# Matrix memory of layer one: the second group of sums is split between the scores on TensorE, and the heads' roots become powers on GpSimd

## The diff under test

TensorE's second group of sums (the backward blocks 0 to 2) becomes three, of 6, 5 and 4 products, which stand before the scores 2, 3 and 4; the tops of the next head move behind score 4. `summed` is still raised three times per head, after the first group, after the last of the three, and after the last group. ScalarE keeps the four squares, now into a tile `squares` of its own, and raises `squared`; the two activations behind them go. GpSimd gets `root(h)`: it waits for `squared`, computes the mean plus epsilon, and raises it to the power -0.5 with a second instruction. `root(h - 2)` stands in GpSimd's loop directly behind the staging of head h, and the root of head 6 behind the loop. The products, their order within a sum, and all other lists stay.

```diff
@@ GpSimd
+            def root(h):
+                pool.wait_ge(squared.sem, squared.base + h + 1)
+                pool.wait_ge(staged.sem, staged.base + min(h + 3, HEADS))
+                chain.step(nc.gpsimd.tensor_scalar(ss[:], squares[:], 1.0 / P, EPS, ALU.mult, ALU.add))
+                chain.sync()
+                nc.gpsimd.tensor_tensor(ss[:], ss[:], exponent[:], ALU.pow).then_inc(rooted.sem, 1)
+                pool.wait_ge(rooted.sem, rooted.base + h + 1)
+
+            chain.step(nc.gpsimd.memset(exponent[:], -0.5))
+            chain.sync()
...
                 nc.gpsimd.tensor_tensor(kS[o, b, :], kT[r, h // 2, :], kS[r, b, :].bitcast(F32),
                                         ALU.subtract).then_inc(staged.sem, 1)
+                if h >= 2:
+                    root(h - 2)
+            root(HEADS - 2)
@@ TensorE
+            GROUPS = (((0, 0), (0, 1), (0, 2)), ((1, 0),), ((1, 1),), ((1, 2),), ((0, 3), (1, 3)))
...
-                        pe.wait_ge(added.sem, added.base + 4 * h - (1 if n == 1 else 0))
-                for d, t in (((0, 0), (0, 1), (0, 2)), ((1, 0), (1, 1), (1, 2)), ((0, 3), (1, 3)))[n]:
+                        pe.wait_ge(added.sem, added.base + 4 * h - (1 if n <= 3 else 0))
+                for d, t in GROUPS[n]:
...
-                mm.then_inc(summed.sem, 1)
+                if n in (0, 3, 4):
+                    mm.then_inc(summed.sem, 1)
...
                 if one_back:
                     weighted_sums(h - 1, 0)
+                    weighted_sums(h - 1, 1)
                 if now:
                     score(h, 2)
                 if one_back:
-                    weighted_sums(h - 1, 1)
+                    weighted_sums(h - 1, 2)
                 if now:
                     score(h, 3)
+                if one_back:
+                    weighted_sums(h - 1, 3)
+                if now:
+                    score(h, 4)
                 if h + 1 < HEADS:
                     spread_tops(h + 1)
                 if now:
-                    score(h, 4)
                     score(h, 5)
                 if one_back:
-                    weighted_sums(h - 1, 2)
+                    weighted_sums(h - 1, 4)
@@ ScalarE
-            def root(h):
+            def square(h):
                 chain = Chain(act, K.act_chain)
                 for t in range(4):
                     act.wait_ge(added.sem, added.base + 4 * h + t + 1)
-                    chain.step(nc.scalar.activation(junk[:], hs(t), ACT.Square, accum_out=ss[:, t:t + 1]))
-                    chain.sync()
-                chain.step(nc.scalar.activation(ss[:], ss[:], ACT.Ln, bias=K.eps[:], scale=1.0 / P))
-                chain.sync()
-                nc.scalar.activation(ss[:], ss[:], ACT.Exp, scale=-0.5).then_inc(rooted.sem, 1)
+                    if t > 0:
+                        chain.sync()
+                    op = nc.scalar.activation(junk[:], hs(t), ACT.Square, accum_out=squares[:, t:t + 1])
+                    if t < 3:
+                        chain.step(op)
+                op.then_inc(squared.sem, 1)
                 chain.close()
...
                 if back:
-                    root(h - 1)
+                    square(h - 1)
```

More of the change, by code:

```diff
@@ L3089, in mlstm_stage @@
     out_ready, staged = K.tail_lat, K.pool_a
+    squared = K.act_d
     order = [4, 5, 0, 1, 2, 3]
@@ L3111, in mlstm_stage @@
         den, ss = sb("den", [P, 2, 4]), sb("ss", [P, 4])
+        squares, exponent = sb("squares", [P, 4]), sb("exponent", [P, 4])
         causal = sb("causal", [P, 2, P])
@@ L3370, in mlstm_stage @@
     for c, n in ((spread, HEADS), (scored, JOBS * HEADS), (summed, 3 * HEADS), (turned, HEADS - 1),
-                 (weighed, JOBS * HEADS), (rooted, HEADS - 1), (first_read, 4 * HEADS - 4), (mixed, JOBS * HEADS),
+                 (weighed, JOBS * HEADS), (rooted, HEADS - 1), (squared, HEADS - 1), (first_read, 4 * HEADS - 4), (mixed, JOBS * HEADS),
                  (den_ready, HEADS - 1), (added, 4 * HEADS - 4), (normed, HEADS - 1), (diag_ready, HEADS),
```

## What the kernel has to compute

```
s   = einsum('bhtd,bhsd->bhts', qc, kc) * exp(logw - m_t[..., None])
num = w_inter[..., None] * einsum('bhvd,bhtd->bhtv', C, qc) + einsum('bhts,bhsv->bhtv', s, vc)
den = w_inter * einsum('bhd,bhtd->bht', n, qc) + sum(s, axis=-1)
h   = num / maximum(abs(den), exp(-m_t))[..., None]
```

```
h = rmsnorm(hf + rev(hb), out_g)        # y * rsqrt(mean(y * y) + 1e-6) * out_g
out = (h * sigmoid(o)) @ w_out
```

## Where the time went without the edit

| | |
|---|---|
| median of three runs | 2772.27 us (2771.08 to 2772.74) |
| span of the profiled execution, first to last instruction | 2769.5 us |
| median less span | 2.8 us |
| the stage, its first instruction to the start of the next stage | 1357.9 to 1487.8 us |
| mean granted TensorE clock | 0.986 of 2.4 GHz |

### Its profile

One profiled execution on the slowest core, in us unless ns is written; L12 is line 12 of the kernel. 1 busy time (PEld: TensorE's weight loads), 2 busy tenths in 40 slices (PEclk: granted clock), 3 DMA queues, 4 the chain that ended last, 5 costly groups with the idle time before them and its releaser, 6 DMA issues. The chain is left out here.

```text
span 2769.5 us, 32464 instructions
## 1 busy us (share of the span) xinstructions
PE 2652.5 (96%) x13424; PEld 2170.3 (78%) x13424; DVE 1522.4 (55%) x2050; ACT 916.3 (33%) x1224; POOL 326.8 (12%) x193
## 2 busy tenths in 40 slices
PE   7998999999999999999888999999999899999998
PEld 5876666688888888888777888888686678888887
DVE  6327899884329536471376543444789833433332
ACT  4332434323212212352275332332333622322221
POOL 2111223000000000000240000000240643000000
PEclk9999999999999999999999999999999999999999
DMA  7011001331125424122001223222120222222321
GB/s 278 22 54 52 31 32 45 132 144 74 62 76 201 149 80 172 46 92 92 18 1 55 83 83 110 99 74 100 61 86 14 81 102 92 76 97 93 106 83 62
DMA packets 37037, 236.10 MB, mean 85 GB/s; under 512 B 4128, under 2 KB 5152, under 8 KB 13216
## 3 DMA queue, kind: packets, MB, share of 16 engines
q1 hardware_dynamic: 36896, 234.11, 23.5%
HBM read 231.99 MB, written 2.10 MB: 85 GB/s over the span
## 5 line engine op out<-in xcount | busy, mean ns | idle before, releaser
L371 PE MATMUL pair<-h_high,w_high 128*128 128x512 f32 x1984 | 715.6, 369 | 6.2 <-POOLq L3897 2.2
L372 PE MATMUL pair<-h_low,w_high 128*128 128x512 f32 x1984 | 711.9, 367 | 0.0
L377 PE MATMUL pair<-h_high,w_low 128*128 128x512 f32 x1984 | 444.5, 366 | 0.7 <-POOL w_low L325 0.7
L325 DVE TENSOR_TENSOR w_low<-ring,w_high 128x2048 fp32r<-128x2048 f32 (+5 forms) x164 | 342.2, 2092 | 180.5 <-ACT w_high L303 172.8
L371 PEld LDWEIGHTS pair<-h_high,w_high 128*128 128x128 f32 x1984 | 374.7, 189 | 72.2 <-issue 5.8
L372 PEld LDWEIGHTS pair<-h_low,w_high 128*128 128x128 f32 x1984 | 375.4, 189 | 64.0 <-issue 1.4
L377 PEld LDWEIGHTS pair<-h_high,w_low 128*128 128x128 f32 x1984 | 346.2, 189 | 62.9 <-POOL w_low L325 1.2
L303 ACT ACTIVATE w_high<-ring 128x2048 fp32r<-128x2048 f32 (+4 forms) x166 | 288.0, 1736 | 304.1 <-PE pair L377 204.0
L371 PE MATMUL pair<-high,w_high 128*128 128x512 f32 (+1 forms) x704 | 249.3, 364 | 0.8 <-DVE low L1305 0.8
L372 PE MATMUL pair<-low,w_high 128*128 128x512 f32 (+1 forms) x704 | 249.3, 364 | 0.0
L313 POOL CAST w_high<-ring 128x1024 fp32r<-128x1024 f32 x25 | 30.6, 1251 | 1288.8 <-DVE coef L726 704.6
(11 more groups left out here) (477 smaller groups left out, 4054.1 us busy)
## 6 DMA issues: line engine op xcount, KB each, us to landing
ring<-in_w_up SPq DMA_DIRECT2D x66, 1024.0 KB, 4.8
ring<-in_w_ada SPq DMA_DIRECT2D x32, 1024.0 KB, 4.9
ring<-in_w_down SPq DMA_DIRECT2D x32, 704.0 KB, 3.9
ring<-in_w_ada0r SPq DMA_DIRECT2D x16, 1024.0 KB, 4.8
ring<-in_w_merge_b SPq DMA_DIRECT2D x14, 1024.0 KB, 4.8
ring<-in_w_down SPq DMA_DIRECT2D x8, 1024.0 KB, 4.7
ring<-in_w_att_in SPq DMA_DIRECT2D x6, 1024.0 KB, 4.8
ring<-in_w_heads SPq DMA_DIRECT2D x6, 1024.0 KB, 4.8
```

The source lines that it names most:

```text
L325: (on or self.nc.vector).tensor_tensor(self.w_low[:, n % 2, 0:floats], self.ring[:, chunk % RING, 0:floats], self.w_high[:, n % 2, 0:float ...
L371: self.nc.tensor.matmul(out[:, a:e], w_high[:, k, at], high[:, k, a:e], start=k == 0, stop=False)
L372: self.nc.tensor.matmul(out[:, a:e], w_high[:, k, at], low[:, k, a:e], start=False, stop=False)
L377: mm = self.nc.tensor.matmul(out[:, a:e], w_low[:, k, at], high[:, k, a:e], start=False, stop=k == kt - 1)
```

## Measured

Change in run time: +0.29%.

| | before | changed |
|---|---|---|
| median | 2771.91 us (2766.38 to 2774.62, 10 runs) | 2779.37 us (2776.63 to 2780.51, 10 runs) |
| span of the profiled execution | 2769.5 us | 2777.5 us |
| stage, first tops to the next stage's first filler | 1358.45 to 1487.82 = 129.37 us | 1355.85 to 1496.46 = 140.61 us |

The ratio is 1.0029, with a 95% interval of 1.0021 to 1.0037: slower, by 7.5 us in the medians. The forecast was 2779.8 us.

The account below looks back on a forecast made before the run. TensorE, busy 96%, would be bound by GpSimd's late staging every second turn: +2.1 us from that chain plus 5.4 of slow clock gives +7.5, on the median of 2772.27 2779.8 us, range 2773 to 2788.

Parts of the forecast that it names:

- part 4: GpSimd's list: the root's wait for squares delays the next staging; TensorE idles about 5 us before heads 3, 5, 7.
- Rival 1: GpSimd's staging isn't late; turns 1 to 7 each save 1.5 us, 2762 us, faster; chance 5%.
- R: Time of the root on GpSimd, multiply-add, power and semaphore steps; taken as 0.75 us, between 0.4 and 2.3.
- rival 3: The power on GpSimd is dear, R of 2.5 to 4 us; 2785 to 2790 us, slower; chance 8%.
- E(h): End of the last group of sums in turn h on TensorE, the sums of head h - 1.
- the chain from E(h) to the scores two turns on: Squares 10.15, root 0.75, staging 6.85, step 0.06: scores of head h+2 no earlier than E(h) + 17.8 us.
- The clock: TensorE falls to 1.2 GHz after each of three 5 us gaps, losing 1.8 us each, 5.4 in all.
- Rival 2: TensorE's clock holds through the 5 us gaps; +2.1 us, 2774 us, no change; chance 15%.
- part 1: TensorE's second group split over scores 2 to 4 fills its 1.45 us starved before the third score.
- Part 2: Root leaves ScalarE, 3.1 us per head; worth nothing by itself, but the condition for the split's gain.
- what follows E(7) is unchanged: The stretch after the last sums of turn 7, to the next stage, was forecast to change by 0.

Follow-up runs that it names:

- e1_root_behind: The changed kernel with each root one place later in GpSimd's list, root(h-3) instead of root(h-2) behind the staging of head h; 2759.2 us, ratio 0.9958.
- e6_fillers: The changed kernel with 20 filler matmuls on TensorE before the first score of heads 3, 5 and 7; 2774.63 us, ratio 1.0014.
- e2_split_only: The kernel before with the split of the second group alone, the roots staying on ScalarE; 2769.65 us, ratio 0.9997.
- e4_behind_no_split: As e1_root_behind, but with TensorE's order and groups of before; 2772.74 us, ratio 1.0004.
- e5_double_power: The changed kernel with a second power instruction in each root, its result thrown away; 2782.57 us, ratio 1.0043.
- e3_wait_only: The changed kernel with TensorE's groups and order of before, the roots on GpSimd in the change's place; 2786.89 us, ratio 1.0056.

## Looking back

### Why the prediction was right, and where its sum was off

- **The step that decided, the order on GpSimd (part 4), held.** The three stalls stand before heads 3, 5 and 7, turns 4 and 6 follow without one, and moving the one call takes all three away (e1_root_behind). Rival 1 had nearly the right price, for another kernel: 2762 forecast, 2759.2 measured once the staging was no longer late. The condition that it named, squares ahead of GpSimd's root, isn't met even there (GpSimd waits 4.29 us for them); the staging that stands behind the root is simply not urgent yet.
- **The root was mis-sized.** R was put at 0.75; from the squares to the start of the staging it takes 1395.01 - 1393.55 = 1.46 us, because the power on 128x4 takes 1.01 and not 0.4. The first one took 1.03, so the code load of some 6 us of the Trainium skill (GPSIMD Engine Reference, section 2.1) isn't seen here; rival 3, a power of 2.5 us or more, is out. E(h) to the squares came to 10.33 (10.15 forecast), staging to 6.99 (6.85). Together the chain from E(h) to the scores two turns on is 18.8 us, not 17.8: 1.0 us, of which R is 0.7, three times. That is the 3.0 us by which E(1) to E(7) exceeded the forecast (96.84 against 93.9).
- **The clock was on the path, and sized a little low.** Turns 3, 5 and 7 took 13.38, 14.30 and 12.70 us from the first score to E, 40.4 in sum; the forecast had 11.85 + 1.8 each less 0.5, 40.45. That the sums agree so closely is luck. At full clock (e6_fillers) the same turns took 34.2 us, 0.9 less than the 35.05 of the forecast, so that the clock cost 6.2 us and not 5.4. Rival 2, that the clock holds, is out: it fell in all three stalls, as the rule of the Trainium skill (TensorE: Matmul & The Clock Gate, "HAM oscillation") says of gaps that recur.
- **The split was priced right where it counts, and too low at the start.** From the first sums to E(1) turn 1 took 10.78 us against 12.23, the 1.45 of part 1. Another 0.91 us came in turn 0, which the prediction had not looked at: the tops, moved behind score 4, no longer wait there (0.46 us for ScalarE before, at 1371.24), nor does a score behind them (0.22 us for VectorE before, at 1374.39).
- **Part 2 held:** without the root's move the split brings nothing in the steady turns (e2_split_only).
- **Left out of the sum:** "what follows E(7) is unchanged" failed by 1.64 us. The wait there is the same 2.6 us in both, but in the changed kernel's profile the clock fell behind it and before it hadn't.

So the stage missed its sum by 3.7 us (11.2 against 7.5): +3.0 for the chain, +1.6 for the end, -0.9 for the beginning. The path and its order were right. That the median came out at the forecast to half a microsecond is luck: in the profile it is the earlier start of the stage, 2.6 us, that hides most of the 3.7. Why the medians differ by 7.5 and the stage by 11.2 isn't settled by one profile of each.

### What to carry to other kernels

When a step moves to an engine with idle time, look at where in its list the idle time lies, and at what is queued behind the new wait: here 42.9 us of GpSimd's idle time were worthless to the place in which the roots were put, and worth 20 us one place later in the list (2779.4 against 2759.2). Here three stalls of 5.67 us on TensorE cost a good third as much again in slow clock (6.2 us), so price both. And where one bound is removed, the next one (here power and norm) should be priced in the same sum, since it lay within some 0.3 us here.

### What the runs showed of the hardware

- GpSimd takes 1.007 us for a power of 128x4 with a tensor of exponents, five times the 0.20 of a multiply-add of the same size; the first one takes 1.03.
- GpSimd and VectorE can hold each other up. A norm that began 0.06 us behind GpSimd's subtraction took 2.29 us instead of 0.69, and ended 0.55 us after that did, while the subtraction kept its 1.80 (e6_fillers). GpSimd's first cast, begun 0.03 us behind a norm, took 1.13 us instead of 0.60, while the norm kept its 0.69 (the changed kernel, at 1395.01). In both the one that began first lost nothing. The norm of the second case:

```profile
1394.98 0.69 DVE L3357 TENSOR_TENSOR rinv<-xT,ss 128x512 f32<-128x512 f32 x1 [0.42 <-POOL ss L3137]
```

- Waits of 2.0 to 2.7 us go either way with the clock. In e2_split_only it held behind three waits of 2.03 to 2.04 us and fell behind a fourth of 2.04. Ahead of the fillers after turn 7 it held at 2.59, 2.69 and 2.57 us (before, e4_behind_no_split, e5_double_power) and fell at 2.57, 2.69 and 2.56 (the changed kernel, e3_wait_only, e6_fillers). So the length of the wait alone doesn't decide it; what does isn't shown. The nine waits for `kS` of 4.06 to 5.69 us (the changed kernel, e3_wait_only, e5_double_power) were all followed by 1.2 GHz.
